# A transformer block: all evictions of the transposed probabilities on ScalarE

**Trace summary.** The page is one execution under the profiler, slowest core; times in us unless marked ns, Lnnn a source line. Parts: engine busy times, 40 slices in busy tenths (PEclk is TensorE's granted clock), DMA queues, the critical chain, the costliest instruction groups (busy, mean ns, idle before and its releaser), DMA issues. The chain is left out here.

```text
span 2604.1 us, 42480 instructions
## 1 busy us (share of the span) xinstructions
PE 2446.4 (94%) x16564; PEld 2125.5 (82%) x16564; DVE 966.6 (37%) x2837; ACT 495.6 (19%) x1267; POOL 225.1 (9%) x268
## 2 busy tenths in 40 slices
PE   5999998998999859999999999999999999999993
PEld 2555555556666549999999999999999999999993
DVE  2555555566666522222222222222222222222222
ACT  1121213233333211111111111111111111111112
POOL 0000000000000010001101010110100000000001
PEclk9999997789999879999999999999999999999997
DMA  9222223111100069777888888999999999999974
GB/s 342 78 69 83 68 83 114 42 62 35 35 31 8 22 220 322 240 238 242 257 251 256 272 270 272 274 282 282 283 303 289 298 297 296 298 287 301 296 213 146
DMA packets 471823, 524.59 MB, mean 201 GB/s; under 512 B 14110, under 2 KB 441716, under 8 KB 471644
## 3 DMA queue, kind: packets, MB, share of 16 engines
q1 hardware_dynamic: 458540, 484.47, 57.6%
q0 software_dynamic: 13104, 37.64, 6.4%
HBM read 482.89 MB, written 39.17 MB: 200 GB/s over the span
## 5 line engine op out<-in xcount | busy, mean ns | idle before, releaser
L1309 PE MATMUL scores<-arena 128*128 128x128 f32 (+11 forms) x8192 | 1033.4, 288 | 0.6 <-issue 0.6
L1309 PEld LDWEIGHTS scores<-arena 128*128 128x128 f32 x8192 | 1027.4, 196 | 0.9 <-issue 0.9
L1327 PE MATMUL bank<-arena 128*128 128x128 f32 (+11 forms) x4096 | 513.1, 284 | 0.0
L1327 PEld LDWEIGHTS bank<-arena 128*128 128x128 f32 x4096 | 503.0, 190 | 0.0
L1428 DVE TENSOR_SCALAR arena<-scores,arena 128x128 f32<-128x128 f32 (+11 forms) x256 | 93.4, 365 | 709.5 <-PE scores L1309 709.5
L1380 ACT ACTIVATE arena<-arena 128x128 f32<-128x128 f32 (+11 forms) x256 | 82.2, 321 | 1049.3 <-DVE arena L1428 1049.3
L1441 DVE TENSOR_SCALAR arena<-bank,arena 128x128 f32<-128x128 f32 (+11 forms) x256 | 108.6, 424 | 419.1 <-PE bank L1327 419.1
L511 PE MATMUL scores<-arena 128*128 128x512 f32 (+2 forms) x512 | 186.4, 525 | 3.1 <-ACT arena L578 3.1
L511 PEld LDWEIGHTS scores<-arena 128*128 128x128 f32 x512 | 97.7, 192 | 86.2 <-issue 57.8
L1235 POOL DMA_INDIRECT x_acc<-arena x49 | 77.0, 1572 | 731.8 <-issue 629.1
L958 ACT ACTIVATE arena<-scores,arena 128x128 f32<-128x128 f32 (+7 forms) x128 | 94.9, 741 | 235.3 <-DVE arena L1022 233.4
(11 more groups left out here) (244 smaller groups left out, 1822.7 us busy)
## 6 DMA issues: line engine op xcount, KB each, us to landing
arena<-in_w_gate_up_dram SPq DMA_DIRECT2D x256, 1024.0 KB, 6.8
arena<-in_w_down_dram SPq DMA_DIRECT2D x128, 1024.0 KB, 6.2
arena<-in_w_ada_dram SPq DMA_DIRECT2D x33, 512.0 KB, 3.9
arena<-in_x_dram SPq DMA_DIRECT2D x17, 512.0 KB, 4.3
arena<-in_w_ada_dram SPq DMA_DIRECT2D x4, 2048.0 KB, 16.2
arena<-in_w_in_dram SPq DMA_DIRECT2D x3, 2048.0 KB, 21.8
x_acc<-arena SPq DMA_DIRECT2D x10, 512.0 KB, 2.9
x_hat<-arena SPq DMA_DIRECT2D x10, 512.0 KB, 2.9
```

The source lines that it names most:

```text
L1309: m = pe.matmul(bank[j % 4][:, half * 256:half * 256 + n], w_slot[j // JP][:, k, lo:lo + 255:2], xT[:, k, 0:n], start=(k == 0), stop=(k == ...
L1327: m = pe.matmul(bank[4 + m_ % 2][:, 0:n], w_slot[NJ + m_ // MP][:, k, lo:lo + P], actT[:, k, 0:n], start=(k == 0), stop=(k == KD - 1))
```

**Timings so far.**

| | before |
|---|---|
| median of 3 runs | 2599.29 us (2597.77 to 2602.17) |
| profiled execution: its own time, its span | 2605.79 us, 2604.1 us |
| TensorE matmuls (PE), busy | 2446.4 us, 94% |
| VectorE (DVE), busy | 966.6 us, 37% |
| ScalarE (ACT), busy | 495.6 us, 19% |
| 600 to 900 us of the span: PE, DVE, ACT busy | 274.6, 193.4, 101.3 us |

**Task.**

```python
# mla_attention, one block of 128 queries; a query reads its own chunk of 64 keys and all earlier ones
sc = jnp.einsum('bhqd,bhkd->bhqk', qb, k).astype(jnp.float32) * scale
sc = jnp.where(_chunk_causal_mask(blk, s), sc, -jnp.inf)
p = jax.nn.softmax(sc, axis=-1).astype(v.dtype)
return jnp.einsum('bhqk,bhkd->bhqd', p, v)
...
# diff_attention: two score matrices, mixed before the product with v
p = jax.nn.softmax(sc, axis=-1)
w = (p[:, :, 0] - lam * p[:, :, 1]).astype(v.dtype)
return jnp.einsum('bhqk,bhkd->bhqd', w, v)
```

**Change tried.** ScalarE copies every group of transposed probabilities, from bank 4 or 5 as it comes, and signals the bank's own semaphore; VectorE's loop over the groups of T is gone. The turns of oT and xT are left as they are.

```diff
--- before.py
+++ after.py
@@ -960,14 +960,12 @@
                     elif kind == "T":
                         U = (HM + HD) * i + u
                         for g in range(g0, g0 + i // 4 + 1):
-                            if g % 2 == 0:
-                                continue
                             k0, k1 = 4 * (g - g0), min(4 * (g - g0) + 4, i + 1)
                             act.wait_ge(s_T, g + 1)
                             if U >= 2:
                                 act.wait_ge(s_pv, U - 1)
                             act.activation(pT[:, U % 2, k0:k1, :].rearrange("p k n -> p (k n)"),
-                                           bank[5][:, 0:(k1 - k0) * P], ACT.Copy).then_inc(s_ev5, 1)
+                                           bank[PTB[g % 2]][:, 0:(k1 - k0) * P], ACT.Copy).then_inc((s_ev4, s_ev5)[g % 2], 1)
                     elif kind in ("oT", "xT"):
                         g = g0 if g0 % 2 else g0 + 1
                         half = g - g0
@@ -1038,15 +1036,6 @@
                         if u < HM:
                             v.wait_ge(s_exp, n + 1)
                             link(v.reciprocal(inv[:, U % 4:U % 4 + 1], total(n)))
-                        for g in range(g0, g0 + i // 4 + 1):
-                            if g % 2:
-                                continue
-                            k0, k1 = 4 * (g - g0), min(4 * (g - g0) + 4, kb)
-                            v.wait_ge(s_T, g + 1)
-                            if U >= 2:
-                                v.wait_ge(s_pv, U - 1)
-                            v.tensor_copy(pT[:, U % 2, k0:k1, :].rearrange("p k n -> p (k n)"),
-                                          bank[4][:, 0:(k1 - k0) * P]).then_inc(s_ev4, 1)
                     elif kind == "PV":
                         U = (HM + HD) * i + u
                         v.wait_ge(s_pv, U + 1)
```

**Predicted.** The prediction took TensorE to set the pace nearly everywhere in attention, the only stage affected. Turn waits of +7 us less 4.5 us of VectorE's relief gave about +2 us, thus 2601.5 us, with 8 chances in 10 for 2593 to 2609.

**Outcome.** The edit hardly moved the run time (+0.42%).

The change makes the kernel slower: 2613.0 us median of 20 executions (2607.27 to 2616.04) against 2599.8 us of 20 before. The ratio is 1.0042, 95% interval 1.0032 to 1.0051, about 11 us. The profiled executions lie closer together: 2611.04 us after and 2605.79 us before by their own times, because the profiled execution of before was one of its slower ones (16 of the 20 were faster).

The account below looks back on a forecast made before the run.

Parts of the forecast that it names:

- TensorE sets the pace and ScalarE's load as such does not matter: In attention, about 520 of 2600 us, TensorE limits nearly everywhere; ScalarE has room for the 72 copies, so order decides.
- VectorE's relief: Where VectorE limits, its mix of the differential probabilities starts earlier, mostly in query blocks 0 to 3, saving 4 to 5 us.
- A wait of about 0.6 us where a turn follows the PV matmuls: Turns of output or normed rows wait for ScalarE's bank 4 copy behind the exponential: 14 turns, about 7 us lost.
- The rival: Waits for the exponential swallow VectorE's gain everywhere, later evictions delay short blocks' PV matmuls: near 2608 us; slower overall 0.26.
- The sum: Over the attention stage, about 7 us of turn waits less 4.5 us saved on VectorE, about +2 us net.
- The range: Time of the whole kernel after the change: 2593 to 2609 us, with 8 chances in 10.

**Why the prediction was wrong.**

The main cause: twelve of the 72 moved copies make TensorE wait, and TensorE then spends longer at half clock. These are the copies of bank 4 in units 2, 5 and 7 of blocks 4 to 7. Moved alone to ScalarE, they took the kernel to 2612.45 us (ratio 1.0040); with all others moved and these left on VectorE it took 2601.74 us (ratio 1.00). ScalarE comes to them only behind an exponential, where VectorE made them beside it, and in TensorE's order of work nothing stands between until they are done.

The clock is the larger part. Mean times were 2612.1 us after (20 executions) and 2601.5 us before (35 executions), at mean granted clocks of 0.9631 and 0.9662. Executions of the kernel before show 2.7 us for each 0.001, so 3.1 x 2.7 = 8.4 us of these 10.6 us go with the clock and 2.2 us with the waits. This is a split by two averages, not a direct reading. The traces bear it out: the steps that TensorE ran wholly at full clock, before and after, grew by 3 to 4 us net, and the waits listed in the profile by about 2 us.

Point by point:

- TensorE sets the pace and ScalarE's load as such does not matter. Right: with 60 of the 72 copies moved, the time was that of before.
- VectorE's relief of 4 to 5 us, mostly in blocks 0 to 3 and hardly in blocks 4 to 7. It was too large and in the wrong place. TensorE's waits for the mix fell by 3.0 us, from 23.9 to 20.9; with blocks 0 to 3 alone changed they stayed at 24.3 us, and with blocks 4 to 7 alone changed they fell to 20.4 us.
- A wait of about 0.6 us where a turn follows the PV matmuls. Right in kind: five turns of the late blocks start 0.7 to 0.9 us later. It was put at 14 turns and about 7 us more; the trace has nine such waits and 5.2 us, where there had been 1.9 us, so the growth was 3.3 us.
- Not foreseen: T of unit 6 in blocks 4 to 6 waits too, 0.4 to 0.7 us more than before. ScalarE has just done the Square of the projection's second half, VectorE waits for that before it takes the next row maximum, and the copy stands behind both and an exponential.
- The rival, that the relief is swallowed everywhere and the PV matmuls of the short blocks are held back too, near 2608 us. It came nearer in time but not by its reasons: TensorE's waits of the PV matmuls for ScalarE's copies went from 7.9 to 8.4 us, and two thirds of the relief came.
- The sum, +7 less 4.5, about +2 us. As a sum of waits it came out near what the runs show (2 to 4 us), but partly by luck: the turns and the relief were both put too high, and T of unit 6 was missing. The sum is the step that failed, because it let TensorE's clock stand as it was. The clock's term, about +8 us, was missing from it, and with it the median left the range at 2613.0 us against an upper end of 2609.
- The range also rested on three executions before, 2597.77 to 2602.17 us. Twenty of them ran from 2595.62 to 2611.07 us.

That the pause itself lowers the clock is borne out by the kernel with nine matmuls put into the waits: more work for TensorE, the same copies on ScalarE, and 2607.2 us instead of 2613.0 us at a mean clock of 0.9654 instead of 0.9631. What such matmuls would do in the kernel before, where there are no new waits, was not run, so they may help for a more general reason. The traces at one place say more: T of unit 6 in block 4 waited 0.77 us before. With the change, with blocks 4 to 7 alone changed, and with the twelve copies alone moved, it waited 1.37 to 1.38 us, and in all three traces TensorE was at half clock within 2 us of the wait's end. With the twelve copies left on VectorE it waited 0.77 us, and with a matmul put in 0.75 us behind that matmul, and the clock stayed at full there. The Trainium skill, "TensorE: Matmul & The Clock Gate", section "A second HAM failure mode: psum-queue depth-cycling", tells of a kernel in which TensorE idles briefly and often between groups of matmuls as it goes through PSUM banks, and its clock goes back and forth. By that rule these waits would cost more than their length, and the runs agree: 10.6 us were lost for 2 to 4 us of waits.

One thing stays open. With the change in blocks 0 to 3 alone the mean clock fell to 0.9643 and the kernel took 2606.53 us, though TensorE's waits hardly grew, and in its trace the clock fell in block 4 behind a wait of 0.77 us that the kernel before has too. So a longer pause is not the only thing that lowers the clock there. Nor is this a fixed price of the early blocks: with 36 harmless copies of the late blocks moved as well, the kernel took 2601.74 us. VectorE's missing copies may shift the rhythm of the early blocks, where TensorE is at half clock for part of the time anyway (0.85 on average from 405 to 660 us before), but no run here shows which shift matters.

**What to carry to other kernels.**

Before moving an eviction to an engine with room, look at what stands ahead of it in that engine's order, and at every place where TensorE has nothing between the eviction and its own next use of the bank. Where TensorE goes between its two clocks in the stage at hand, a new wait of 0.5 us may cost several times its length, so read the granted clock of the stage, and of several executions, before giving a sum of waits as the answer. A move can be done by unit: sixty of these copies left the time as it was, twelve cost 11 us.

**What was unexpected of the hardware.**

- The unchanged kernel ran from 2595.5 to 2611.2 us in 35 executions, with mean clocks from 0.968 to 0.963; a single profile of each kernel showed 5 us of the 11 us.
- Work added to TensorE made a kernel faster: nine matmuls of 128x256, 0.65 to 0.70 us each, brought the median from 2613.0 to 2607.2 us.
- In block 4, a wait of TensorE that grew from 0.77 to 1.38 us was followed by half clock in all three traces that had it. From 632 to 655 us the mean clock was 0.98 before and 0.78 after, but also 0.70 with blocks 0 to 3 alone changed, in which block 4's own instructions were as before.
